# Layer 1's output on two column groups, and five smaller moves of scale tiles, rows, xc and the K/V stores

### What does this kernel compute?

```python
def _layer(x, mods, params, attend):
    g1, g2, w_in_l, conv_l, pool_w_l, pool_s_l, w_out_l, wq_l, sk_l, u_l, v_l = params
    sh1, sc1, gt1, sh2, sc2, gt2 = mods      # silu(c) @ w_ada + b_ada, in six parts
    h = _rmsnorm(x, g1) * (1 + sc1) + sh1
    a_in, a_b, a_c, p_in, q, k, v = jnp.split(h @ w_in_l, IN_SPLITS, axis=-1)
    y_attn, ctx_kv = attend(q, k, v)
    y = jnp.concatenate([_short_conv(a_in, a_b, a_c, conv_l),
                         _multi_pool(p_in, pool_w_l, pool_s_l), y_attn], axis=-1)
    x = x + gt1 * (y @ w_out_l)
    h = _rmsnorm(x, g2) * (1 + sc2) + sh2
    x = x + gt2 * _peer(h, wq_l, sk_l, u_l, v_l)   # 8 heads, top 16 experts each, rows of u and v gathered
    return x, ctx_kv
```

### What was edited?

- Layer 1's output projection takes its four tiles in pairs, one tile on the first 64 columns of PE's output and the other on the next 64 (`mixed`); the gating by gt1 then goes over four pieces of 256 columns. Layer 0 keeps its form.
- In layer 1 two of the four tiles of the second norm's scale come ahead of the output tiles in the stream and are used in attention (heads 4 to 7 now have two halves each); the third is used between the two halves of the output, the fourth behind the second norm's root.
- c's row is loaded once (4 KB) and spread over the partitions by two matmuls with a row of ones, and ACT takes silu from PSUM; the last norm's gain row is spread in the same way.
- xc of layer 0, the core's own rows of x, is selected from xs by 16 matmuls with one-hot columns and copied out by ACT, in place of a load.
- K and V are stored by indirect DMAs, four for K and one for V in each layer, whose row numbers are out of bounds on all cores but core 0.

The diff without declarations and the host's side (names of signals, the parameter list, the layout of k_t):

```diff
@@ -92,7 +92,8 @@
 IN_ATTENTION = ([[(j, 0), (j, 1)] for j in ADA_SHIFT2[1:] + ADA_SCALE2 + ADA_GATE2[:1]],
-                [[(ADA_SHIFT2[n // 2], n % 2)] for n in range(NH)])
+                [[(ADA_SHIFT2[n // 2], n % 2)] for n in range(4)] +
+                [[(j, 0), (j, 1)] for j in ADA_SHIFT2[2:] + ADA_SCALE2[:2]])
 EARLY = 2
@@ -123,7 +124,7 @@
             tiles += project[0:4] + gate1 + project[4:6] + shift2[0:2] + project[6:8] + shift2[2:4] + project[8:]
-            tiles += output + scale2
+            tiles += scale2[0:2] + output + scale2[2:4]
         if l + 1 < DEPTH:
@@ -317,6 +321,12 @@
         return 2 + k % 6 if l else k
+    def mixed(l, j):
+        if l:
+            return ps[(j % 2) * NCT[1]:(j % 2 + 1) * NCT[1], j // 2, 0:TCOLS]
+        return ps[0:NCT[0], j // 2, (j % 2) * TCOLS:(j % 2 + 1) * TCOLS]
@@ -438,8 +448,17 @@
-            pool.dma_start(k_t[l], kT[:, :, 0:TCTX]).then_inc(kv_st.sem, 16)
-            pool.dma_start(v_n[l], vN[:, 0]).then_inc(kv_st.sem, 16)
+            if l == 0:
+                chain.then(G.tensor_copy(store[:], const("store")))
+            for c in range(4):
+                pool.indirect_dma_start(k_t.rearrange("l c p m -> (l c p) m"),
+                                        bass.IndirectOffsetOnAxis(ap=store[:, 5 * l + c:5 * l + c + 1], axis=0),
+                                        kT[:, c, 0:TCTX], None, bounds_check=DEPTH * 4 * P - 1, oob_is_err=False) \
+                    .then_inc(kv_st.sem, 16)
+            pool.indirect_dma_start(v_n.rearrange("l m c -> (l m) c"),
+                                    bass.IndirectOffsetOnAxis(ap=store[:, 5 * l + 4:5 * l + 5], axis=0),
+                                    vN[:, 0], None, bounds_check=DEPTH * P - 1, oob_is_err=False).then_inc(kv_st.sem, 16)
@@ -448,6 +467,8 @@
             G.memset(gring_mix[:, :, 0:D], 0.0).then_inc(ring_clr.sem, 1)
+            if l + 1 == DEPTH:
+                pool.dma_start(xn[0:1, 1], fg_row).then_inc(fg_ld.sem, 16)
             pool.wait_ge(ring_clr.sem, 2 * l + 2)
@@ -458,14 +479,17 @@
                                         bounds_check=DEPTH * EXPERTS - 1, oob_is_err=False).then_inc(g_ld[R % GR].sem, 16)
-            if l + 1 == DEPTH:
-                pool.wait_ge(ada_used.sem, 2 * DEPTH * N_ADA)
-                pool.dma_start(c_b[0:NCT[1]], fg_row.to_broadcast([NCT[1], D])).then_inc(fg_ld.sem, 16)
...
         mm, turn = nc.tensor.matmul, nc.tensor.transpose
+        pe.wait_ge(ones_rdy.sem, 1)
+        pe.wait_ge(c_ld.sem, 16)
+        for half in range(2):
+            last = mm(ps[:, half], hid[0:1, 0:P], h2[0:1, half * 512:(half + 1) * 512], start=True, stop=True)
+        last.then_inc(c_mm.sem, 1)
+        pe.wait_ge(silu_rdy.sem, 1)
         pe.wait_ge(cst_ld.sem, 16)
@@ -503,6 +527,15 @@
             pe.wait_ge(htd_evac.sem, htd_evac.at(l, KC // 2))
+            if l == 0:
+                for half in range(2):
+                    for b in range(NBK[0]):
+                        for s in range(4):
+                            at_row, at_col = SEG_C[0] * s, SEG_W[0] * s + HALO_L
+                            last = mm(ps[at_row:at_row + SEG_C[0], half], sel[:, b, at_col:at_col + SEG_C[0]],
+                                      xs[:, b, half * 512:(half + 1) * 512], start=b == 0, stop=b == NBK[0] - 1)
+                last.then_inc(xc_mm.sem, 1)
@@ -585,8 +618,8 @@
                         pe.wait_ge(o_evac.sem, o_evac.at(l, m - 1))
-                    if l and m == 0:
-                        pe.wait_ge(xc_evac.sem, 1)
+                    if m == 0:
+                        pe.wait_ge(xc_evac.sem, xc_evac.at(l, 1))
                     values = [vN[:, b, cols] for b in range(NBK[l])] + [cv[:, cols]]
@@ -605,15 +638,17 @@
             pe.wait_ge(pool_evac.sem, pool_evac.at(l, 2))
-            for j in range(N_OUT):
-                w = weight("out", j)
-                for k in range(KC):
-                    last = mm(ps[0:n_own, j // 2, (j % 2) * TCOLS:(j % 2 + 1) * TCOLS], yT[:, k, 0:n_own], w[:, k],
-                              start=k == 0, stop=k == KC - 1)
-                last.then_inc(w_used.sem, 1)
-                if j % 2:
-                    pe.wait_ge(w_used.sem, ordinal["out", l, j])
-                    pe.sem_inc(xo_mm.sem, 1)
+            for j in range(0, N_OUT, 2):
+                together = [(j, j + 1)] if l else [(j,), (j + 1,)]
+                for some in together:
+                    w = [weight("out", i) for i in some]
+                    for k in range(KC):
+                        for i, w_i in zip(some, w):
+                            last = mm(mixed(l, i), yT[:, k, 0:n_own], w_i[:, k], start=k == 0, stop=k == KC - 1)
+                    last.then_inc(w_used.sem, len(some))
+                pe.wait_ge(w_used.sem, ordinal["out", l, j + 1])
+                pe.sem_inc(xo_mm.sem, 1)
@@ -698,16 +733,23 @@
                     gate_row(l, GT2, 4)
+                    if l + 1 == DEPTH:
+                        pe.wait_ge(fg_ld.sem, 16)
+                        for half in range(2):
+                            last = mm(ps[0:n_own, 4 + half], ident[0:1, 0:1].to_broadcast([1, n_own]),
+                                      xn[0:1, 1, half * 512:(half + 1) * 512], start=True, stop=True)
+                        last.then_inc(fg_mm.sem, 1)
...
         A = nc.scalar.activation
-        act.dma_start(c_b[:], c_row.to_broadcast([P, D])).then_inc(c_ld.sem, 16)
+        act.dma_start(h2[0:1], c_row).then_inc(c_ld.sem, 16)
         act.dma_start(vec[:], vecs).then_inc(vec_ld.sem, 16)
...
         act.dma_start(cst[:], consts).then_inc(cst_ld.sem, 16)
-        act.wait_ge(c_ld.sem, 16)
-        A(c_b[:], c_b[:], ACT.Silu).then_inc(silu_rdy.sem, 1)
+        act.wait_ge(c_mm.sem, 1)
+        A(c_b[:], ps[:, 0:2].rearrange("p a n -> p (a n)"), ACT.Silu).then_inc(silu_rdy.sem, 1)
         act.wait_ge(cst_ld.sem, 16)
@@ -742,9 +784,8 @@
                   scale=gs[:, l, 0, k:k + 1], bias=mods[:, l, SH1 + k:SH1 + k + 1]).then_inc(hta_evac.sem, 1)
-            if l:
-                act.wait_ge(xc_mm.sem, 1)
-                nc.scalar.copy(xc[0:n_own], ps[0:n_own, 0:2].rearrange("p a n -> p (a n)")).then_inc(xc_evac.sem, 1)
+            act.wait_ge(xc_mm.sem, xc_mm.at(l, 1))
+            nc.scalar.copy(xc[0:n_own], ps[0:n_own, 0:2].rearrange("p a n -> p (a n)")).then_inc(xc_evac.sem, 1)
@@ -760,8 +801,6 @@
                 last.then_inc(pja_evac.sem, 1)
-            if l == 0:
-                act.dma_start(xc[:], xc_n).then_inc(x_ld.sem, 16)
             for n in range(NH + 2):
@@ -1064,14 +1104,21 @@
             dve.wait_ge(gt_evac.sem, gt_evac.at(l, 1))
-            if l == 0:
-                dve.wait_ge(x_ld.sem, 32)
-            else:
-                dve.wait_ge(xc_evac.sem, 1)
+            dve.wait_ge(xc_evac.sem, xc_evac.at(l, 1))
             for half in range(2):
...
                 dve.wait_ge(xo_mm.sem, xo_mm.at(l, half + 1))
-                V.tensor_tensor(xn[0:n_own, 1, cols], ps[0:n_own, half], gt1_row[0:n_own, cols], ALU.mult).then_inc(xg_rdy.sem, 1)
+                if l == 0:
+                    last = V.tensor_tensor(xn[0:n_own, 1, cols], ps[0:n_own, half], gt1_row[0:n_own, cols], ALU.mult)
+                else:
+                    for c in range(2):
+                        at_row, at_col = c * n_own, half * 512 + c * TCOLS
+                        last = V.tensor_tensor(xn[0:n_own, 1, at_col:at_col + TCOLS], mixed(l, 2 * half + c),
+                                               gt1_row[at_row:at_row + n_own, at_col:at_col + TCOLS], ALU.mult)
+                last.then_inc(xg_rdy.sem, 1)
+                if l and half == 0:
+                    modulate(l, ADA_SCALE2[2], 0)
+                    modulate(l, ADA_SCALE2[2], 1)
                 dve.wait_ge(xg_rdy.sem, xg_rdy.at(l, half + 1))
@@ -1082,13 +1129,12 @@
             else:
-                for j in ADA_SCALE2:
-                    modulate(l, j, 0)
-                    modulate(l, j, 1)
+                modulate(l, ADA_SCALE2[3], 0)
+                modulate(l, ADA_SCALE2[3], 1)
                 modulation_done(l, SH2, SC2 + KC, (1,))
...
             dve.wait_ge(mod_rdy.sem, mod_rdy.at(l, 3))
-            dve.wait_ge(kv_st.sem, kv_st.at(l, 32))
+            dve.wait_ge(kv_st.sem, kv_st.at(l, 80))
             for k in range(1, KC, 2):
@@ -1140,8 +1186,8 @@
         n = NCT[1]
-        dve.wait_ge(fg_ld.sem, 16)
-        V.tensor_tensor(xs[0:n, 1], xs[0:n, 0], c_b[0:n], ALU.mult).then_inc(out_g.sem, 1)
+        dve.wait_ge(fg_mm.sem, 1)
+        V.tensor_tensor(xs[0:n, 1], xs[0:n, 0], ps[0:n, 4:6].rearrange("p a n -> p (a n)"), ALU.mult).then_inc(out_g.sem, 1)
         chain.then(inverse_root(DEPTH, 0, 1, n))
@@ -1247,6 +1293,9 @@
         put(f"skip{l}", np.where(needed, l * EXPERTS, 2 * DEPTH * EXPERTS)[:, None])
+    for l in range(DEPTH):
+        first = [P * (4 * l + c) for c in range(4)] + [P * l] if core == CTX_AT[0] else [8 * DEPTH * P] * 5
```

(22 more changed lines are left out.)

### What does the profiler show before the change?

The page is one execution under the profiler, slowest core; times in us unless marked ns, Lnnn a source line. Parts: engine busy times, 40 slices in busy tenths (PEclk is TensorE's granted clock), DMA queues, the critical chain, the costliest instruction groups (busy, mean ns, idle before and its releaser), DMA issues.

```text
span 862.0 us, 7526 instructions; the slowest of 8 cores (849.2 to 862.0 us)
## 1 busy us (share of the span) xinstructions
PE 596.7 (69%) x2228; PEld 313.3 (36%) x2228; DVE 499.0 (58%) x1186; ACT 280.0 (32%) x799; POOL 296.6 (34%) x265
## 2 busy tenths in 40 slices
PE   0499987568668686776666666765989486676673
PEld 0478876443224232322222222223877253111020
DVE  3723774726455665656656654444344648788975
ACT  1211231213234343423424242224113025354553
POOL 4100270142332333233433332402007017567780
PEclk9989998877999999999999999999979888768897
DMA  8999999999999999999999999999998979999993
GB/s 275 338 315 341 341 340 320 346 344 345 338 347 349 345 352 342 355 335 349 351 343 338 347 343 354 351 352 352 318 318 325 334 242 327 354 335 354 333 343 125
DMA packets 43273, 285.68 MB, mean 331 GB/s; under 512 B 7584, under 2 KB 7712, under 8 KB 9184
## 3 DMA queue, kind: packets, MB, share of 16 engines
q0 software_dynamic: 29104, 185.36, 61.6%
q1 hardware_dynamic: 13408, 96.74, 33.1%
q10 hardware_dynamic: 720, 3.09, 1.1%
HBM read 305.87 MB, written 1.31 MB: 356 GB/s over the span
## 4 chain that ended last, share of the span: by engine, by line
DMA 50%; PE 25%; DVE 12%; issue 5%; ACT 4%; POOL 2%; SPq 0%; POOLq 0%; DVEq 0%; PEldq 0%
DMA gring<-in_uv_dram,idx 25%; DMA gring_mix<-in_uv_dram,idx 18%; PE ps L517 9%; PE ps L686 6%; DMA wring<-in_ada_t_dram 4%; DVE wring L892 4%; PE ps L644 3%; DVE gring L1116 3%; DMA wring<-in_q_t_dram 2%; PE ps L611 2%; DVE gring_mix L1116 2%; PE ps L546 2%; POOL gring L458 2%; DMA wring<-in_in_t_dram 1%; ACT diag L857 1%
## 5 line engine op out<-in xcount | busy, mean ns | idle before, releaser
L686 PE MATMUL ps<-gring,diag 128*128 128x512 f32 (+1 forms) x480 | 215.1, 666 | 109.3 <-ACT diag L857 107.3
L1116 DVE CUSTOM_DVE_ANT_0 gring<-gring,h 128x1024 f32<-128x1024 f32 x120 | 146.8, 1226 | 135.8 <-DMA gring<-in_uv_dram,idx 134.7
L458 POOL DMA_INDIRECT gring<-in_uv_dram,idx x120 | 144.6, 1205 | 213.4 <-PE ps L686 157.1
L686 PE MATMUL ps<-gring_mix,diag 128*128 128x512 f32 (+1 forms) x288 | 130.6, 699 | 63.8 <-ACT diag L857 62.3
L686 PEld LDWEIGHTS ps<-gring,diag 128*128 128x128 f32 (+1 forms) x480 | 66.1, 181 | 254.2 <-ACT diag L857 200.6
L892 DVE CUSTOM_DVE_ANT_0 wring<-wring,c_b 128x1024 f32<-128x1024 f32 x96 | 115.9, 1237 | 57.1 <-DMA wring<-in_ada_t_dram 45.4
L851 ACT ACTIVATE act_h<-hid 128x1 f32<-128x1 f32 x192 | 38.9, 203 | 314.5 <-DVE hid L1116 314.4
L1116 DVE CUSTOM_DVE_ANT_0 gring_mix<-gring_mix,h 128x1024 f32<-128x1024 f32 x72 | 88.3, 1226 | 74.9 <-DMA gring_mix<-in_uv_dram,idx 74.5
L458 POOL DMA_INDIRECT gring_mix<-in_uv_dram,idx x72 | 86.8, 1206 | 113.5 <-PE ps L686 102.6
L686 PEld LDWEIGHTS ps<-gring_mix,diag 128*128 128x128 f32 (+1 forms) x288 | 39.5, 183 | 148.1 <-ACT diag L857 118.1
L517 PE MATMUL ps<-hT,wring 128*128 128x128 f32 (+4 forms) x512 | 81.1, 317 | 7.9 <-DVE hT L1010 3.5
(11 more groups left out here) (142 smaller groups left out, 529.1 us busy)
## 6 DMA issues: line engine op xcount, KB each, us to landing
wring<-in_ada_t_dram SPq DMA_DIRECT2D x48, 1024.0 KB, 18.9
wring<-in_in_t_dram SPq DMA_DIRECT2D x20, 1024.0 KB, 18.8
wring<-in_q_t_dram SPq DMA_DIRECT2D x16, 1024.0 KB, 13.2
wring<-in_out_t_dram SPq DMA_DIRECT2D x8, 1024.0 KB, 21.8
sk<-in_sk_t_dram POOLq DMA_DIRECT2D x2, 1024.0 KB, 14.9
gring<-in_uv_dram,idx POOLq DMA_INDIRECT x120
gring_mix<-in_uv_dram,idx POOLq DMA_INDIRECT x72
xs<-in_x_n_dram ACTq DMA_DIRECT2D x1, 1024.0 KB, 17.9
```

Of the source, the lines that this page charges most:

```text
L458: pool.indirect_dma_start(slot(R)[0:NROW[l]], None, uv, bass.IndirectOffsetOnAxis(ap=idx[0:NROW[l], r:r + 1], axis=0), bounds_check=DEPTH ...
L686: last = mm(sums(l, half), diag[0:n_row, R % DIAGS, 0:n_own], slot(R)[0:n_row, D + half * 512:D + (half + 1) * 512], start=r == 0, stop=r ...
L1116: V.tensor_tensor_reduce(slot(R)[0:n_row, 0:D], slot(R)[0:n_row, 0:D], h2[0:n_row], 1.0, 0.0, ALU.mult, ALU.add, hid[0:n_row, r:r + 1]).th ...
```

### How long did it take before?

| | before |
|---|---|
| time, median of 3 runs | 865.71 us (861.92 to 866.37) |
| time of the profiled execution | 863.82 us |
| its span on the slowest core (core 0) | 862.0 us |
| spans of the eight cores | 849.2 to 862.0 us |
| PE busy | 596.7 us (69%) |
| DVE busy | 499.0 us (58%) |
| POOL busy | 296.6 us (34%) |
| ACT busy | 280.0 us (32%) |
| DMA moved by core 0 | 285.68 MB, mean 331 GB/s |
| share of the gathers' queue in 16 DMA engines | 61.6% |
| share of the weights' queue | 33.1% |

### Faster or slower?

Run time went down by 1.5%.

The kernel after takes 851.03 us (median of 10 runs), the kernel before 863.57 us (median of 10 runs taken beside them). The ratio is 0.9845, with a 95% interval from 0.9826 to 0.9863: 13.4 us less at 863.57. The ratio uses fast runs alone (one of the ten of the kernel after was slow, 863.51 us) and is not the quotient of the two medians, which would be 0.9855. The profiled execution took 850.29 us. Its eight cores span 841.7 to 848.5 us, against 849.2 to 862.0 us; cores 2, 6, 7 and 0 now lie within 2 us of one another.

What follows compares the result with a forecast made beforehand. It took the kernel as DMA-bound, except from 640 to 720 us, where PE and DVE set the pace. 6.8 + 6.9 - 2.5 gave 11.2 us, about 9 after late tiles, plus 2 for bytes: 855 us, range 848 to 863.

Steps and rivals of the forecast that it cites:

- The output on two column groups gives 6.8 us: Layer 1's output: two PE pieces, 14.2 us together, should take about 7.4 us, like a queries group; 6.8 us less.
- Six of eight DVE pieces leave the wait behind the second norm, 6.9 us: Layer 1, behind the norm: of eight 1.14 us DVE pieces delaying the second norm's scale, two remain; 6.9 us less.
- Attention gives 2.5 us of it back: Layer 1's attention: four added DVE pieces, 4.6 us, against some 0.8 us free per head; 2.5 us given back.
- The output tiles come two tiles later in the stream and cost 2 us: Layer 1's output tiles come 2 MB, about 6 us, later in the stream; 2 us more given back.
- Both together, the moved scale tiles were to give 6.9 - 2.5 - 2 = 2.4 us: Layer 1's moved scale tiles: 6.9 us won behind the norm, less 2.5 us for attention and 2 us for late tiles.
- Fewer bytes give 2 us: Dropped loads and stores: 1.25 MB are 3.7 us at 334 GB/s; counted as 2, since some fall in idle time.
- The matmuls that select xc cost nothing: Layer 0: 16 matmuls, about 4 us on four column groups, ahead of a 21.17 us tile wait where DMA is full; free.
- The gain is bounded by DMA idle time, 80 x 0.14 = 11.2 us on core 0: Core 0, 640 to 720 us: the 11.2 us from output, norm and attention equals the stretch's DMA idle time.

### Why was the prediction right, and where a term was off?

The main cause of the 13.4 us is that the front of layer 1 was a chain of PE and DVE work with idle DMA under it, and the output projection on two column groups, one link of that chain, now takes half of its time (14.3 us before, 7.6 us with this part alone). With that part alone the kernel took 855.3 us, 0.9921 of before (interval 0.9893 to 0.9949): 6.8 us, half of the whole gain. The rest is 4.3 us from the loads and stores that went and 2.1 us from the moved scale tiles, each measured alone. The forecast was 855 us (848 to 863), 10.7 us less than 865.71; measured were 851.03 us, 13.4 us less by the ratio.

- *The output on two column groups gives 6.8 us.* Right. Two tiles side by side on PE ran in 3.6 to 3.7 us, the same as a pair of query tiles, where the tiles one after another had taken 7.1 us; alone the part measured 6.8 us.
- *Six of eight DVE pieces leave the wait behind the second norm, 6.9 us.* Right to the tenth: from the norm to the first query matmul it is 14.4 us before and 7.5 us after, on every core.
- *Attention gives 2.5 us of it back.* Mis-sized; this is the step that failed. It was taken as DVE work against free DVE time. In four kernels that have the added DVE pieces in attention (the kernel after, and three that differ from before or after in one part), this stretch took 37.4 us on the prompt cores and 38.3 us on the sample cores; in four that have not (the kernel before among them), 31.5 and 32.3 us. That is about 6 us, for 4.6 us of DVE work. The pieces run in pairs in the last four heads, and each pair holds up two chains: the pooling on POOL, which took 11.1 to 11.3 us in place of 7.6 us on all cores, and attention itself, where PE waited 1.81 us on core 0 for a softmax operation behind a pair. The two chains end within 1.2 us of one another on every core, so the 3.6 us of the pooling can't be counted on top of the other, and how the 6 us part between them is not resolved. Behind both, the 16 records that spread gt1 ran at the lower clock and took 3.2 to 3.7 us in place of 2.0 us. With the pieces run behind the pooling instead, attention took 30.9 and 33.0 us and the pooling 7.6 us. The time did not fall with it (0.9876 of before, interval 0.9842 to 0.9910), as DVE then waited for the third scale tile on every core, and PE for the second pair of output tiles on five.
- *The output tiles come two tiles later in the stream and cost 2 us.* Did not happen in the kernel after. No core waits for an output tile of layer 1 there. The risk was real, though: with the first two scale tiles' pieces run behind the pooling, the buffers came free later, and PE waited 1.5 to 2.8 us for the second pair of output tiles on five of eight cores.
- *Both together, the moved scale tiles were to give 6.9 - 2.5 - 2 = 2.4 us.* Alone they gave 2.1 us (0.9976, interval 0.9956 to 0.9997). That this fits is luck: attention cost some 3.5 us more than was allowed and the late tiles nothing. By the profiles 6.9 - 6 = 0.9 us are left, which is inside that interval (0.3 to 3.8 us), and so is 2.1 us.
- *Fewer bytes give 2 us.* Mis-sized, too low. The rows spread by PE, the selected xc and the indirect stores alone measured 4.3 us (0.9950, interval 0.9932 to 0.9968). The discount for bytes that fall in idle time looks wrong, as core 0's DMA share is 0.99 to 1.00 from 40 to 588 us, but which bytes count in full was not shown. With the loads alone put back, and the matmuls that replace them taken out, the kernel was at 0.9886 in place of 0.9845. That is 3.5 us, near the full price of 1.25 MB (3.7 us at 334 GB/s), but the two intervals overlap. Whether the stores on one core give anything was not resolved (0.9885, interval 0.9823 to 0.9946, with plain stores on all).
- *The matmuls that select xc cost nothing.* Right in the effect; they took 6.1 us and not 4 us, and delayed layer 0's output by 2 us (127.7 to 129.6 us), but its first query matmul came at 152.7 in place of 155.9 us, because that had waited 21.17 us for a tile and not for PE. Part of the 6.1 us came back at once: the first piece of the input projection behind them took 7.12 us with the granted clock at 1.00, where it had taken 10.06 us at 0.71.
- *The gain is bounded by DMA idle time, 80 x 0.14 = 11.2 us on core 0.* Fair, but not shown to be a bound: the share went from 0.86 to 0.98, which is 9.6 us used, and the bytes came on top. The gathers behind took back only 2 us of core 0's 16.7 us.

So the terms add up to 11.2 us, 0.5 us more than the 10.7 us of the forecast, which was rounded. Measured one by one they are 6.8 us and not 6.8, 2.1 us and not 2.4, and 4.3 us and not 2. The bytes are the one term that makes the forecast too small; the price of attention was missed by more, but the 2 us set aside for late tiles and not needed covered most of it.

### What carries over to other kernels?

Where DMA is full, count bytes at or near their full price and compute at nothing; where the DMA share drops, count the chain, and take the drop as a guess at the ceiling. When DVE work is moved into a free gap, look at what else it holds up and not only at DVE's own idle time: the DVE operation behind it that PE waits for, and what POOL does beside it. Here 4.6 us of pieces cost some 6 us, and a chain on POOL grew by half. Moving the use of a tile also moves the transfer that takes over its buffer. Two matmul groups with 64 output columns each are worth pairing on PE whenever the kernel has already shown the price of such a pair in a row of its own.

### What did the runs show of the hardware?

**POOL stands still beside DVE's products.** Pooling's last wide sum on POOL (128x96) took 0.36 us in a gap of DVE and 2.84 us beside two DVE products of 1.2 us each that ran back to back. Here are both engines on core 0 of the kernel after:

```profile
646.73 2.84 POOL L433 TENSOR_TENSOR s_a<-s_b 128x96 f32<-128x96 f32 x1
647.00 1.21 DVE L931 CUSTOM_DVE_ANT_0 wring<-wring,c_b 128x1024 f32<-128x1024 f32 x1
...
648.14 1.21 DVE L931 CUSTOM_DVE_ANT_0 wring<-wring,c_b 128x1024 f32<-128x1024 f32 x1
...
649.63 0.29 POOL L434 COPY s_a<-s_b 64x64 f32<-64x64 f32 x1
```

DVE keeps its 1.2 us, and POOL's next operation starts 0.3 us after the second product has ended. POOL's record begins 0.3 us ahead of the first product, so the trace does not say which of the two was issued first. Spans on POOL are rough, but the sum over the pooling is not: 7.6 us on all 32 cores of the four kernels without the added pieces beside it, and 11.1 to 11.3 us on all 32 cores of the four that have them. Which operation is hit depends on where the products fall: on core 1 of the kernel after the same sum took 0.35 us, the 64x64 copy behind it 2.46 us in place of 0.24 us, and the pooling 11.1 us all the same. The Trainium skill, page "SBUF — State Buffer", section "Summary: rules for kernel authors", says that when a DVE instruction has two inputs in SBUF while GpSimd reads SBUF, the one that is issued second is blocked until the first has finished, and advises to schedule the one that is off the critical path. This case's trace agrees in that one engine waits and the other does not, and both inputs of these products (the tile and silu(c)) lie in SBUF; here POOL waited until two products in a row had ended, 2.84 us for a sum of 0.36 us.

**PE's clock after a wait.** Stretches of core 0 in the kernel after, with the stretch, its length, busy time of PE, PEld, DVE, ACT and POOL, PEclk, DMA share and GB/s:

```profile
647.80:652.00 4.20, 1.78 (x14) 1.34 (x13) 1.98 (x6) 1.08 (x5) 3.83 (x9) 0.57 1.01 363
652.90:656.60 3.70, 3.70 (x20) 3.48 (x19) 0.00 (x0) 0.47 (x2) 2.88 (x3) 0.50 0.98 325
```

In the first PE was busy for 1.78 of 4.20 us; it waited 1.81 us for DVE and 0.63 us for POOL. In the second it spreads gt1's row with the granted clock at 0.50, which is the 1.2 GHz level. In the kernel before, the same 16 records follow a stretch in which PE was busy throughout:

```profile
657.70:659.90 2.20, 2.20 (x21) 1.80 (x21) 0.53 (x3) 1.19 (x6) 2.12 (x7) 1.00 0.53 223
659.90:661.90 2.00, 2.00 (x19) 1.88 (x19) 0.00 (x0) 0.50 (x2) 2.00 (x3) 1.00 0.85 270
```

There they take 2.00 us at 2.4 GHz, and 3.73 us after the wait. On all 32 cores of the four kernels with DVE's added pieces in attention they took 3.2 to 3.7 us; on 27 of the 32 cores of the other four 2.00 us, and on the remaining five 2.7 to 3.7 us. So a wait of PE can cost more than its own length, though it is not the only thing that brings the lower clock.

The other way round, work ahead of a piece can raise its clock. The first piece of layer 0's input projection, on core 0 of the kernel before, and of the kernel after, where the matmuls that select xc run just ahead of it:

```profile
43.87:53.93 10.06, 10.05 (x32) 8.04 (x32) 2.38 (x4) 1.59 (x3) 0.00 (x0) 0.71 1.01 305
```

```profile
48.77:55.89 7.12, 7.11 (x34) 5.93 (x32) 1.41 (x3) 2.87 (x4) 0.00 (x0) 1.00 1.00 337
```

**Four column groups.** The 16 matmuls that select xc have 32 output columns each and go to four column groups in turn; they took 6.08 us with a granted clock of 0.59 in the stretch (same columns):

```profile
42.69:48.77 6.08, 6.08 (x33) 1.52 (x33) 2.38 (x4) 0.00 (x0) 0.00 (x0) 0.59 1.02 346
```

A gathered round's two matmuls with the same 512 columns take 2.00 us, so 16 in a row would be 16 us, and at this clock more (an estimate). The Trainium skill, page "TensorE: Matmul & The Clock Gate", section "Part 3: Packing small matmuls — row/col tiling", says that matmuls at different tile positions run concurrently in the array; the trace agrees, here for four groups (6.08 us) and in the output for two (3.63 us where one after another took 7.07 us).
